# A last stage with the root taken out of the matmul: tokens stationary, weights split in two parts and streamed

## The chip, the cores and the metric

The kernel runs on all 8 cores of one Trainium2 chip, as one program with different data. Each core has its own 65 tokens (64 of the prompt, 1 sample) and reads all the weights. The metric is the device time of the slowest core, in microseconds. Within a core, TensorE (PE) multiplies, ScalarE (ACT) and VectorE (DVE) work elementwise, GpSimd (POOL) gathers pages and SyncE (SP) issues the loads; they run their own instruction queues in order and meet at semaphores.

## The reference

One decoder layer: norm, a combined projection, stick-breaking attention and a chunked gating MLP, an output projection, a SwiGLU FFN, and a last stage, which is what the change touches:

```python
def rmsnorm(x, g):
    xf = x.astype(jnp.float32)
    y = xf * lax.rsqrt(jnp.mean(xf * xf, axis=-1, keepdims=True) + EPS)
    return (y * g.astype(jnp.float32)).astype(x.dtype)

def layer_out(...):
    ...
    f = rmsnorm(h, g_ffn)
    h = h + (jax.nn.silu(f @ w_gate) * (f @ w_up)) @ w_down
    h = h + jax.nn.sigmoid(rmsnorm(h, g_ple) @ w_ple_gate) * (p @ w_ple_proj)
    return h
```

D_MODEL is 2048, D_FF 5632, all data float32. `w_ple_gate` is 2048 x 2048, 16 MB.

## The kernel before, in words

Activations lie feature-major: 128 features on the partitions, 16 blocks of them (KT), 65 tokens (MINE) along the free axis. `h` is 128 x 16 x 65.

**Weights** come in units of 1 MB (128 x 2048), in the fixed order of the list `UNITS`: the projections, the output projection, 88 units of gate and up, 44 of down, and last 16 units `ple`, each holding all 16 row blocks of one column tile of `w_ple_gate`. SP issues one load per unit into 7 slots (`ring` with 3, `late_ring` with 4); a slot is asked for again when the semaphore that `release()` names says that its unit has been used.

**Two ways to multiply.** `plain()` multiplies in float32 with the weight block stationary and the tokens moving, padded from 65 to 112 columns (`wide`). `three()` works on split operands: a high part in float32r (written by ACT, `split_high`, line 551) and a low part, the rest (by DVE, `split_low`, line 770), and adds three products, high x high, high x low and low x high. In the FFN the tokens are stationary there and 512 weight columns move (line 1085). Splitting works in jobs of half a unit (128 x 1024). From the FFN on there are 6 slots for split jobs, `w_hi`, `w_lo`, `w_hi_late`, `w_lo_late` three in each pair; `job_before()` says that job j may overwrite its slot when PE has used job j - 6 (semaphore `job_used`).

**The end of the program before.** After the last FFN job ACT copies the four banks of the down result (65 x 2048) to `down` (line 746). Then for each of 16 tiles: PE transposes it (line 1425), DVE adds it to `h` (line 1019) and multiplies by the norm weights into `hg`, which shares its buffer with `y` (line 1020), ACT squares the new `h` (line 707), and PE adds the squares over the features with a matrix of ones (line 1079). ACT takes the root (lines 555, 556), DVE multiplies `hg` by it into `f` (line 1027). Then 16 column tiles by `plain()` (line 1121): 16 float32 matmuls, ACT's sigmoid (line 754), and DVE's product with `proj` and sum with `h` (lines 1067, 1068). SP writes `y` in four parts. `proj`, the product with `w_ple_proj`, was made ahead of the FFN.

The order on each engine is the order of the code in its block; nothing reorders it.

## Time and profile before

| | us |
|---|---|
| runs | 1020.96, 933.72, 934.41 |
| median | 934.41 |
| the profiled execution's own time | 930.47 |
| its span, slowest core | 928.6 |
| spans of the 8 cores | 921.1 to 928.6 |
| PE busy | 871.3 (94%) |
| weight loads of PE busy | 668.6 (72%) |
| DVE busy | 502.4 (54%) |
| ACT busy | 403.2 (43%) |
| mean DMA rate | 250 GB/s, over 330 in the FFN |

The span goes from the first to the last instruction of a core; the execution's own time has 1.9 us around it. A matmul in float32 stands in the profile as two records, one in float32r as one. Matmuls overlap their neighbours, so the duration of one (0.4 us at 512 columns) is longer than the distance between two starts. Shares are means over stages with different limits; the rows further below are taken from single stages.

### The profile page before, as it was taken

What the parts mean: (1) busy time and instruction counts of PE and PEld (TensorE: products, weight loads), DVE (VectorE), ACT (ScalarE), POOL (GpSimd) and SP (SyncE); (2) the same over time, 40 slices, a digit from 0 to 9 for tenths busy, and PEclk for the clock granted to TensorE, in tenths of its full rate; (3) what the DMA queues carried; (4) which work ended last, traced back from release to release, by engine and by line L of the source; (5) the groups of instructions that cost most, each with busy time, mean ns of one, the idle gap of its engine ahead of it and who ended that gap; (6) DMA issues with size and microseconds to landing.
All of it is one profiled execution on the core that took longest, in us unless ns stands there. A gap on an engine that the chain in (4) does not pass through costs nothing.

```text
span 928.6 us, 12303 instructions; the slowest of 8 cores (921.1 to 928.6 us)
## 1 busy us (share of the span) xinstructions
PE 871.3 (94%) x5128; PEld 668.6 (72%) x5128; DVE 502.4 (54%) x606; ACT 403.2 (43%) x513; POOL 73.3 (8%) x72
## 2 busy tenths in 40 slices
PE   2799999999999999999899999989997999998998
PEld 2599999999788788999555555445553555545898
DVE  5932211122375424222798777778877787785211
ACT  4421111112353200212877666667666676665100
POOL 6950000000022101000000000000000000000000
PEclk9799999999999999999999999999999999998799
DMA  7655455554244465779999999999999999999491
GB/s 222 199 183 184 183 183 183 184 184 184 91 150 125 139 202 158 257 223 256 276 337 339 332 341 337 339 335 336 342 339 336 341 341 335 337 340 342 139 286 49
DMA packets 36647, 231.83 MB, mean 250 GB/s; under 512 B 5808, under 2 KB 6576, under 8 KB 10224
## 3 DMA queue, kind: packets, MB, share of 16 engines
q1 hardware_dynamic: 33696, 222.11, 71.8%
q0 software_dynamic: 2752, 8.93, 3.1%
q8 instruction: 40, 0.66, 0.3%
q14 instruction: 15, 0.12, 0.1%
q10 hardware_dynamic: 144, 0.01, 0.0%
HBM read 229.97 MB, written 1.07 MB: 249 GB/s over the span
## 4 chain that ended last, share of the span: by engine, by line
PE 58%; DMA 29%; DVE 8%; ACT 3%; issue 1%; SPq 0%; ACTq 0%
DMA late_ring<-w_units 20%; PE banks L1085 19%; PE banks L1121 16%; DMA ring<-w_units 9%; PE banks L1113 9%; PE banks L1236 6%; PE banks L1079 4%; DVE x_lo L777 3%; DVE w_lo L770 2%; DVE w_lo_late L770 2%; PE banks L1276 2%; ACT w_hi L551 1%; PE banks L1171 1%; PE banks L1315 1%; PE banks L1152 1%
## 5 line engine op out<-in xcount | busy, mean ns | idle before, releaser
L551 ACT ACTIVATE w_hi<-ring 128x1024 fp32r<-128x1024 f32 x89 | 92.5, 1055 | 100.7 <-PE banks L1276 65.5
L770 DVE TENSOR_TENSOR w_lo<-ring,w_hi 128x1024 fp32r<-128x1024 f32 x89 | 111.7, 1271 | 42.0 <-ACT w_hi L551 41.4
L770 DVE TENSOR_TENSOR w_lo<-late_ring,w_hi 128x1024 fp32r<-128x1024 f32 x75 | 90.2, 1223 | 35.4 <-ACT w_hi L551 34.5
L551 ACT ACTIVATE w_hi<-late_ring 128x1024 fp32r<-128x1024 f32 x75 | 77.4, 1056 | 50.6 <-DMA late_ring<-w_units 43.0
L770 DVE TENSOR_TENSOR w_lo_late<-late_ring,w_hi_late 128x1024 fp32r<-128x1024 f32 x75 | 89.9, 1221 | 15.0 <-ACT w_hi_late L551 14.6
L1121 PE MATMUL banks<-x_mine,ring 128*128 128x112 f32 (+1 forms) x768 | 89.9, 277 | 0.6 <-DVE z L825 0.6
L1121 PEld LDWEIGHTS banks<-x_mine,ring 128*128 128x128 f32 x768 | 88.6, 194 | 0.7 <-DVE z L825 0.7
L551 ACT ACTIVATE w_hi_late<-late_ring 128x1024 fp32r<-128x1024 f32 x75 | 77.1, 1052 | 23.1 <-DMA late_ring<-w_units 18.7
L1085 PE MATMUL banks<-w_hi,f_hi 128*65 128x512 f32 x178 | 72.5, 407 | 7.7 <-DVE w_lo L770 4.4
L1113 PE MATMUL banks<-x_hi,w_hi 128*128 128x258 f32 x256 | 56.7, 304 | 23.6 <-DVE w_lo L770 14.4
L770 DVE TENSOR_TENSOR w_lo_late<-ring,w_hi_late 128x1024 fp32r<-128x1024 f32 x57 | 68.4, 1220 | 13.2 <-ACT w_hi_late L551 13.0
L1085 PE MATMUL banks<-w_hi_late,f_hi 128*65 128x512 f32 x174 | 69.6, 400 | 3.6 <-DVE w_lo_late L770 2.7
L1085 PE MATMUL banks<-w_lo,f_hi 128*65 128x512 f32 x178 | 70.6, 396 | 0.0
L1085 PE MATMUL banks<-w_hi,f_lo 128*65 128x512 f32 x178 | 70.3, 395 | 0.0
L1085 PE MATMUL banks<-w_hi_late,f_lo 128*65 128x512 f32 x174 | 68.5, 393 | 0.0
L1085 PE MATMUL banks<-w_lo_late,f_hi 128*65 128x512 f32 x174 | 68.3, 393 | 0.0
L551 ACT ACTIVATE w_hi_late<-ring 128x1024 fp32r<-128x1024 f32 x57 | 58.7, 1052 | 19.4 <-DMA ring<-w_units 16.0
L1113 PEld LDWEIGHTS banks<-x_hi,w_hi 128*128 128x128 f32 x256 | 41.3, 198 | 26.6 <-issue 15.4
L1113 PE MATMUL banks<-x_hi,w_lo 128*128 128x258 f32 x256 | 53.8, 293 | 0.0
L1113 PE MATMUL banks<-x_lo,w_hi 128*128 128x258 f32 x256 | 53.7, 293 | 0.0
L1085 PE MATMUL banks<-w_hi,x_hi 128*128 128x512 f32 x128 | 52.3, 409 | 0.0
L1085 PE MATMUL banks<-w_hi,x_lo 128*128 128x512 f32 x128 | 50.5, 394 | 0.0
(219 smaller groups left out, 1417.5 us busy)
## 6 DMA issues: line engine op xcount, KB each, us to landing
ring<-w_units SPq DMA_DIRECT2D x115, 1024.0 KB, 11.8
late_ring<-w_units SPq DMA_DIRECT2D x91, 1024.0 KB, 17.9
x_raw<-x_t SPq DMA_DIRECT2D x8, 516.0 KB, 7.4
h<-x_own SPq DMA_DIRECT2D x1, 520.0 KB, 7.0
y_t<-y SPq DMA_DIRECT2D x4, 130.0 KB, 4.3
k_t<-k_ring POOLq DMA_DIRECT2D x8, 32.5 KB, 2.2
w_mix<-w_s_t SPq DMA_DIRECT2D x1, 256.0 KB, 4.8
b_mix<-b_s SPq DMA_DIRECT2D x1, 256.0 KB, 4.5
```

The costliest lines, as they stand in the source:

```text
L551: act.activation(w_high(job), src, ACT.Copy).then_inc(w_hi_done, 1)
L770: dve.tensor_tensor(w_low(job), src, w_high(job), ALU.subtract)\
L777: dve.scalar_tensor_tensor(out=x_lo[:, k, :], in0=x_raw[:, i % X_SLOTS, k % 2, :], scalar=gain_mix[:, k:k + 1], in1=x_hi[:, k, :], op0=ALU ...
L1079: return pe.matmul(dst, ones[:, :], src, start=first, stop=last)
L1085: mm = pe.matmul(acc, s, m, start=first and n == 0, stop=last and n == 2, **kw)
L1113: mm = pe.matmul(k_ps(hd)[:, a, :], w, x[:, k, a * HALF:(a + 1) * HALF], start=k == 0 and n == 0, stop=k == KT - 1 and n == 2)
L1121: mm = pe.matmul(acc, block_of(n, k), moving(k), start=k == 0, stop=k == KT - 1)
L1152: mm = pe.matmul(z_ps[:, c * OWN:(c + 1) * OWN], k_ring[:, hd % K_RING, c * P:(c + 1) * P], q[:, hd, 0:OWN], start=True, stop=True)
L1171: mm = pe.matmul(cum, tri[:, :] if later == c else ones[:, :], soft[:, later, :, :].rearrange("p h n -> p (h n)"), start=later == c, stop= ...
L1236: mm = pe.matmul(acc, block_of(n, t % 2 * HEADS + hd), wide(moving, hd), start=hd == 0, stop=hd == HEADS - 1)
L1276: mm = pe.matmul(vs_ps, xs_pair[:, 2 * k:2 * k + P], w, start=k == 0 and w is w_h, stop=k == KT - 1 and w is w_l)
L1315: mm = pe.matmul(av_ps[:, hd * OWN:(hd + 1) * OWN], v_tok[:, c, hd * P:(hd + 1) * P], z[:, c, hd, :], start=c == 0, stop=c == SLOT_CHUNKS - 1)
```

## The change

The last stage leaves `plain()` and uses `three()`.

- The units `ple` join the list `SPLIT`. Their 32 jobs follow the FFN's in the same 6 slots; four of them (`PLE_AHEAD`) are split in the FFN's loop, four more while the first tile is prepared, the others inside the loop over the tiles. A unit's slot is free when its low part is written.
- ACT copies three banks of the down result, DVE the fourth. PE transposes four tiles into one bank, and DVE adds and multiplies four tiles at a time (128 x 260).
- The matmul no longer waits for the root: `g_hi` and `g_lo` are the split parts of h times its norm weights. For tile m the tokens (65) are stationary, and 128 weight columns move; the result is token-major, 65 x 128.
- The squares of `h` are summed to one value per token by 16 matmuls of one column, behind tile 0. The root is a value per partition there, and ACT applies it as the scale of the sigmoid.
- PE transposes the sigmoid back to feature-major, behind the matmuls of the following tile, and DVE finishes tile m - 2.
- Buffers move so that `g_hi` and `g_lo` lie over data that is no longer used; GpSimd's clearing of the spare columns of `f` goes.

```diff
-SPLIT += [unit for unit in UNITS if unit[0] in ("gate", "up", "down")]
+SPLIT += [unit for unit in UNITS if unit[0] in ("gate", "up", "down", "ple")]
 JOBS = 2 * (HEADS + V_UNITS)
-FFN_JOBS = 2 * len(SPLIT) - JOBS
+PLE_JOBS = 2 * KT
+PLE_FIRST = 2 * len(SPLIT) - PLE_JOBS
+FFN_JOBS = PLE_FIRST - JOBS
+PLE_AHEAD = 4
+GROUPS = KT // 4
...
-    if kind in ("k", "v", "gate", "up", "down"):
+    if kind in ("k", "v", "gate", "up", "down", "ple"):
         return "w_lo_done", 2 * SPLIT.index((kind, i)) + 2
...
@@ scalar engine
-            for job in range(FFN_JOBS):
+            for job in range(FFN_JOBS + PLE_AHEAD):
                 split_high(JOBS + job)
...
-            for a in range(4):
+            for a in range(3):
                 act.wait_ge(job_used, JOBS + FFN_JOBS - 1 + a // 2)
                 act.activation(down[0:MINE, a * 512:(a + 1) * 512], banks[0:MINE, a, :], ACT.Copy).then_inc(down_done, 1)
             act.preload_act_table_set("natural_log_exp_and_others")
-            square_h(1)
-            root_h(1)
+            for a in range(GROUPS):
+                act.wait_ge(hg_done, KT + a + 1)
+                act.activation(g_hi[:, 4 * a:4 * a + 4, :], hg[:, 4 * a:4 * a + 4, :], ACT.Copy).then_inc(f_hi_done, 1)
+            for a in range(GROUPS):
+                act.activation(f[:, 4 * a:4 * a + 4, :], h[:, 4 * a:4 * a + 4, :], ACT.Square).then_inc(h_sq_done, 1)
+            for job in range(PLE_AHEAD, 2 * PLE_AHEAD):
+                split_high(PLE_FIRST + job)
+            act.wait_ge(r_sum_ready, 1)
+            rsqrt(r_own[0:MINE, :], r_own_ps, eps[0:MINE, 0:1], 1.0 / D_MODEL, r_h_done)
+            act.wait_ge(r_h_done, 2)
             for m in range(KT):
-                act.wait_ge(ple_ready, m + 1)
-                if m >= 2:
-                    act.wait_ge(y_done, m - 1)
-                act.activation(gate_sig[:, m % 2, :], tile_ps(m), ACT.Sigmoid).then_inc(sig_done, 1)
+                for job in (2 * PLE_AHEAD + 2 * m, 2 * PLE_AHEAD + 2 * m + 1):
+                    if job < PLE_JOBS:
+                        split_high(PLE_FIRST + job)
+                act.wait_ge(job_used, PLE_FIRST + 2 * m + 2)
+                if m >= 8:
+                    act.wait_ge(sig_turned, m - 7)
+                act.activation(sig_tok(m), gate_ps(m), ACT.Sigmoid, scale=r_own[0:MINE, 0:1]).then_inc(sig_done, 1)
@@ vector engine
+            dve.wait_ge(job_used, JOBS + FFN_JOBS)
+            dve.tensor_copy(down[0:MINE, 3 * 512:], banks[0:MINE, 3, :]).then_inc(down_last, 1)
+            def low_g(a):
+                part = slice(4 * a, 4 * a + 4)
+                dve.wait_ge(f_hi_done, GROUPS + a + 1)
+                dve.tensor_tensor(g_lo[:, part, :], hg[:, part, :], g_hi[:, part, :], ALU.subtract).then_inc(f_lo_done, 1)
+            for a in range(GROUPS):
+                part = slice(4 * a, 4 * a + 4)
+                dve.wait_ge(down_turned, a + 1)
+                chained(dve.tensor_tensor(h[:, part, :], h[:, part, :], down_turned_ps(a), ALU.add), final_done)
+                dve.tensor_tensor(hg[:, part, :], h[:, part, :],
+                                  gain_ple[:, part].unsqueeze(2).to_broadcast([P, 4, MINE]), ALU.mult).then_inc(hg_done, 1)
+                if a:
+                    low_g(a - 1)
+            low_g(GROUPS - 1)
...
             for m in range(KT):
-                dve.wait_ge(sig_done, m + 1)
-                chained(dve.tensor_tensor(y[:, m, :], gate_sig[:, m % 2, :], proj[:, m, :], ALU.mult))
-                dve.tensor_tensor(y[:, m, :], y[:, m, :], h[:, m, :], ALU.add).then_inc(y_done, 1)
+                for job in (2 * PLE_AHEAD + 2 * m, 2 * PLE_AHEAD + 2 * m + 1):
+                    if job < PLE_JOBS:
+                        split_low(PLE_FIRST + job)
+                if m >= 2:
+                    finish(m - 2)
@@ tensor engine
+            def sum_own():
+                pe.wait_ge(h_sq_done, KT + GROUPS)
+                for k in range(KT):
+                    mm = pe.matmul(r_own_ps, f[:, k, :], ones[:, 0:1], start=k == 0, stop=k == KT - 1)
+                mm.then_inc(r_sum_ready, 1)
+            def turn_sig(m):
+                pe.wait_ge(sig_done, m + 1)
+                if m < TILE_BANKS:
+                    pe.wait_ge(final_done, GROUPS)
+                    pe.wait_ge(r_h_done, 2)
+                else:
+                    pe.wait_ge(y_step, m - TILE_BANKS + 1)
+                pe.transpose(sig_turned_ps(m), sig_tok(m), ident[0:MINE, 0:MINE]).then_inc(sig_turned, 1)
             for m in range(KT):
-                if m < TILE_BANKS:
-                    pe.wait_ge(h_done, 2 * KT - TILE_BANKS + m + 1)
-                else:
-                    pe.wait_ge(sig_done, m - TILE_BANKS + 1)
-                plain("ple", m, wide_ps(m), with_f(1, m == 0)).then_inc(ple_ready, 1)
+                for part in range(2):
+                    job = PLE_FIRST + 2 * m + part
+                    pe.wait_ge(w_lo_done, job + 1)
+                    if part == 0 and m >= 4:
+                        pe.wait_ge(sig_done, m - 3)
+                    for b in range(BLOCKS // 2):
+                        k = part * BLOCKS // 2 + b
+                        if m == 0 and k % 4 == 0:
+                            pe.wait_ge(f_lo_done, GROUPS + k // 4 + 1)
+                        w_h, w_l = (w[:, b * P:(b + 1) * P] for w in (w_high(job), w_low(job)))
+                        mm = three(gate_ps(m), (g_hi[:, k, :], g_lo[:, k, :], w_h, w_l), k == 0, k == KT - 1)
+                    mm.then_inc(job_used, 1)
+                if m == 0:
+                    sum_own()
+                else:
+                    turn_sig(m - 1)
+            turn_sig(KT - 1)
```

The queue of ACT at the end of the program before, from the copies of the down result on (`gate_sig` is the sigmoid's result, `h_sq` a tile's squares):

```order
278 L746 ACTIVATE down<-banks 65x512 x4
279 L747 ACT_TABLE_LOAD
280 L707 ACTIVATE h_sq<-h 128x65 x16
281 L555 ACTIVATE r_h<-banks,eps 128x65
282 L556 ACTIVATE r_h<-r_h 128x65
283 L754 ACT_TABLE_LOAD
284 L754 ACTIVATE gate_sig<-banks 128x65 x16
```

And with the change (line 569 is `split_high`; the sigmoid, line 777, writes into `hidden`):

```order
280 L757 ACTIVATE down<-banks 65x512 x3
281 L758 ACT_TABLE_LOAD
282 L761 ACTIVATE g_hi<-y 128x260 x4
283 L763 ACTIVATE f<-h 128x260 x4
284 L569 ACTIVATE w_hi_late<-late_ring 128x1024 x2
285 L569 ACTIVATE w_hi<-ring 128x1024 x2
286 L573 ACTIVATE r_own<-banks,eps 65x1
287 L574 ACTIVATE r_own<-r_own 65x1
288 L569 ACTIVATE w_hi<-ring 128x1024
289 L569 ACTIVATE w_hi_late<-ring 128x1024
290 L777 ACT_TABLE_LOAD
291 L777 ACTIVATE hidden<-banks,r_own 65x128
```

Two splits now stand ahead of each sigmoid for the first twelve tiles, the table load and the first sigmoid behind those of unit 4.

The queue of DVE with the change, after the last splits of the FFN's loop (line 793 is `split_low`, of which eight stand between the parts of `g` and the first product; line 1078 is the copy of the fourth bank):

```order
351 L1078 COPY down<-banks 65x512 [waits job_used]
352 L1088 TENSOR_TENSOR h<-h,banks 128x260 [waits down_turned]
353 L1089 TENSOR_TENSOR y<-h,gain_ple 128x260 [waits final_done]
354 L1088 TENSOR_TENSOR h<-h,banks 128x260 [waits down_turned]
355 L1089 TENSOR_TENSOR y<-h,gain_ple 128x260 [waits final_done]
356 L1083 TENSOR_TENSOR g_lo<-y,g_hi 128x260 [waits f_hi_done]
357 L1088 TENSOR_TENSOR h<-h,banks 128x260 [waits down_turned]
358 L1089 TENSOR_TENSOR y<-h,gain_ple 128x260 [waits final_done]
359 L1083 TENSOR_TENSOR g_lo<-y,g_hi 128x260 [waits f_hi_done]
```

The low part of a group of four stands behind the sum and the product of the next group.

## Rows read from the trace of the kernel before

**Rows 1.** The page's first line.

```profile
span 928.6 us, 12303 instructions; the slowest of 8 cores (921.1 to 928.6 us)
```

**Rows 2.** Windows: start and end, length, busy of each engine, granted clock, DMA share, GB/s.

```profile
840.00:850.00 10.00, 8.98 (x38) 4.71 (x36) 6.64 (x6) 5.58 (x7) 0.00 (x0) 1.00 1.01 339
850.00:860.00 10.00, 7.32 (x34) 5.94 (x34) 5.22 (x23) 5.10 (x14) 0.00 (x0) 0.70 0.76 285
860.00:870.00 10.00, 8.41 (x36) 7.52 (x37) 3.67 (x14) 3.16 (x8) 0.00 (x0) 0.50 0.07 26
```

**Rows 3.** The chain of waits at the end: start us, us, what.

```profile
844.65 1.07 ACT w_hi_late L551
...
847.03 3.00 PE banks L1085 x12
...
853.23 0.07 PE banks L1425
...
864.54 0.27 ACT r_h L556
...
865.74 59.93 PE banks L1121 x512
```

**Rows 4.** Timeline, splits of ACT and DVE in the FFN: start us, us, what.

```profile
800.12 2.01 ACT L551 ACTIVATE w_hi<-late_ring 128x1024 fp32r<-128x1024 f32 x2 [1.91 <-DMA late_ring<-w_units]
801.22 2.36 DVE L770 TENSOR_TENSOR w_lo<-late_ring,w_hi 128x1024 fp32r<-128x1024 f32 x2 [1.56 <-ACT w_hi L551]
...
809.34 2.01 ACT L551 ACTIVATE w_hi<-late_ring 128x1024 fp32r<-128x1024 f32 x2 [0.96 <-DMA late_ring<-w_units]
```

**Rows 5.** Timeline, ACT after the FFN.

```profile
850.05 1.08 ACT L746 ACTIVATE down<-banks 65x512 f32<-65x512 f32 x2 [0.31 <-PE banks L1085]
851.15 1.28 ACT L747 ACT_TABLE_LOAD   x1
```

**Rows 6.** DVE by line and shape: busy us, mean ns, idle before.

```profile
L1045 DVE TENSOR_TENSOR hidden<-silu,banks 65x512 f32<-65x512 f32 x11 | 7.4, 677 | 0.0
...
L1038 DVE TENSOR_TENSOR f_lo<-f,f_hi 128x260 fp32r<-128x260 f32 x4 | 1.7, 430 | 3.2 <-ACT f_hi L721 3.2
```

**Rows 7.** Timeline, ACT's last sigmoid.

```profile
925.70 0.23 ACT L754 ACTIVATE gate_sig<-banks 128x65 f32<-128x65 f32 x1 [3.35 <-PE banks L1121]
```

**Rows 8.** PE by line and shape (stationary, moving): matmuls, then weight loads.

```profile
L1121 PE MATMUL banks<-x_mine,ring 128*128 128x129 f32 x256 | 30.1, 275 | 0.6 <-DVE z L825 0.6
...
L1315 PE MATMUL banks<-z,v_tok 128*128 128x64 f32 x64 | 7.3, 274 | 0.0
...
L1113 PEld LDWEIGHTS banks<-x_lo,w_hi 128*128 128x128 f32 x256 | 41.8, 199 | 0.0
...
L1085 PEld LDWEIGHTS banks<-w_lo,f_hi 128*65 128x65 f32 x178 | 24.2, 136 | 12.9
```

**Rows 9.** Timeline, PE: neighbouring starts of float32r matmuls at three places.

```profile
22.57 0.63 PE L1113 MATMUL banks<-x_lo,w_hi 128*128 128x258 f32 x2
23.00 0.63 PE L1113 MATMUL banks<-x_hi,w_lo 128*128 128x258 f32 x2
...
103.16 0.40 PE L1113 MATMUL banks<-x_hi,w_lo 128*128 128x258 f32 x2
103.40 0.41 PE L1113 MATMUL banks<-x_hi,w_hi 128*128 128x258 f32 x2
...
848.00 0.39 PE L1085 MATMUL banks<-w_lo_late,hidden_hi 128*65 128x512 f32 x1
...
848.23 0.40 PE L1085 MATMUL banks<-w_hi_late,hidden_lo 128*65 128x512 f32 x1
```

**Rows 10.** Windows with PE partly idle, columns as in Rows 2.

```profile
28.00:32.00 4.00, 2.02 (x14) 1.64 (x14) 4.00 (x3) 1.98 (x5) 3.84 (x3) 1.00 0.05 6
...
36.00:40.00 4.00, 2.67 (x16) 2.16 (x16) 4.00 (x3) 1.93 (x4) 3.84 (x3) 0.77 1.04 340
...
440.00:444.00 4.00, 2.63 (x24) 2.45 (x22) 1.85 (x5) 3.34 (x13) 0.00 (x0) 1.00 0.69 262
```

## What the change was predicted to do

> **What bounds the kernel now.** The page comes first: the span is 928.6 us [rows 1], and the profiled execution as a whole took 930.47 us. The windows of the end come next [rows 2]. Up to 850 the DMA share is 1.01: the FFN is bound by its weights. From 850 on it falls, to 0.07 past 860, no engine is full, and PE's granted clock goes from 1.00 (2.4 GHz) to 0.50 (1.2 GHz). The chain of waits names the pieces [rows 3]: last FFN matmul done at 850.03, then copies, transposes, squares and sums in turn, the root's second half at 864.54, the scaling, and from 865.74 one unbroken PE stretch of 59.93 us for 16 tiles. After its end, 925.67, the core needs 2.9 us more. The change acts on these three pieces alone; the first 850 us issue the same work in the same order, and I cost them at nothing.
>
> **The change, part by part.** I keep one clock, that of the profiled execution.
>
> 1. *From the last FFN matmul to the first gate matmul.* ACT and DVE now split the first two units of the last stage (four jobs) before ACT copies the down result. Units arrive 3.07 us apart (three of them from 800.12 to 809.34, [rows 4]) and the last FFN unit was there at 844.65 [rows 3], so the two land at about 847.7 and 850.8. ACT ends the fourth job two splits later (2.01 us for a pair, [rows 4]), at 852.8, and its three copies take 1.6 us more [rows 5]. DVE ends the fourth low part at 852.8 + 1.2 = 854.0 (2.36 for a pair, [rows 4]) and its copy of the last bank, costed as the 65x512 product (677 ns, [rows 6]), at 854.7; the transposes of the first three groups fit before that. Each group of four tiles then costs DVE two 128x260 operations and one for the low part, 0.43 us each [rows 6]. The first low part stands behind the second group: 854.7 + 4 x 0.43 + 0.43 = 856.9 for the first gate matmul. That is 8.8 us before the 865.74 of now. Bounds: 854.8 if both units are there when ACT is free (the loads of all seven slots have nearly ended at 860, where the DMA share drops to 0.07 [rows 2], so they may be early), 858.5 if the groups wait for each other. The sixteen interleaved sums, the wait for the root and the scaling are off this path.
>
> 2. *Price of one gate matmul.* Now 16 tiles are 512 records in 59.93 us [rows 3], two records for each fp32 product: 3.75 us a tile, the first at half clock. The new tile is 16 blocks x 3 products = 48 one-record matmuls, 65 tokens stationary, 128 columns moving. No row has one: the narrowest such fp32r matmul has 258 columns. Its starts are 120 ns apart (0.24 us for two), those of 512 columns 230 ns [rows 9]. Both are columns / 2.4 GHz plus 13 to 17 ns, so 128 columns give 53 + 14 = 67 ns, 3.2 us a tile. Weight loads agree: 136 ns for 65 columns against 188 to 199 for 128 is 0.83 to 1.0 ns a column, 54 to 65 ns for 65, which hides beside the other [rows 8]. Lower bound 56 ns (no fixed part): 2.7 us a tile. Upper bound from the nearest shape, the plain fp32 product with 129 columns: 2 x 117.6 = 235 ns, 11.3 us a tile [rows 8]. I take 67 since type, stationary width and record count are those of the first two rows. At half clock it is 108 ns (two of 258 columns in 0.43 us, [rows 9]), 5.2 us a tile.
>
>    The Trainium skill, "TensorE: Matmul & The Clock Gate", section "Back-to-back issue gap", speaks against this: it gives about 81 ns for a sustained pair of weight load and 128-column matmul, which would make 3.9 us a tile and add 11 us. The page's 131 ns for 512 columns is not what the trace shows (230 ns, [rows 9]).
>
> 3. *A new wait on PE, which the diff hides.* There are six slots of split weights, so ACT's split of job j waits until PE has used job j - 6. In iteration m ACT splits jobs 2m+8 and 2m+9 and only then takes sigmoid m; job 2m+9 needs job 2m+3, the end of tile m+1. PE, behind tile m+1, transposes sigmoid m and can't go on to tile m+2 before. So after each of tiles 1 to 12 PE stands while ACT makes one split and one sigmoid. Queued behind that transpose are 48 matmuls whose weights are long ready; behind ACT's wait stands the very sigmoid that PE needs. Price: drain of the last matmul about 0.2, split 1.05 [rows 4], sigmoid of 128 columns 0.3 to 0.35 (0.23 at 65, [rows 7], and 0.08 to 0.12 for the rest and the scale operand), two hand-overs and the transpose 0.25 (a transpose that is ready takes 0.07, [rows 3]): 1.8 us. Bounds 1.4 and 2.2. For m = 12 to 15 ACT has no splits, and nothing stands.
>
> 4. *The root.* It is 16 sums of one column, 32 records behind tile 0, costed as those of 64 columns, 114 ns [rows 8]: 3.6 us (2 at least, with loads of 65 columns). The squares on ACT (4 x 0.4) are done before tile 0 ends. The second table load of 1.28 us [rows 5] now stands between split 9 and sigmoid 0, so the first stall is 3.1 us.
>
> 5. *What is beside other work.* DVE has 2.36 us for two splits [rows 4] and about 0.5 for two short operations, 2.9 us per tile, and DMA 3.07, both under the 5.0 us period; unit 11 is asked for at about 872 and needed some 25 us later. Had the stall not been there, these two would be nearly the bound at 3.2.
>
> Sum: tile 0 from 856.9 at half clock to 862.1; root sums to 865.7; tile 1 to 868.9; stall to 872.0; eleven times 3.2 + 1.8 = 55.0, to 927.0; tiles 13 to 15 with two transposes 9.8, to 936.8; last sigmoid, its transpose and the rest 3.2 (2.9 of now and 0.3), to 940.0. That is 11.4 us over the span of 928.6, so 941.9 for the profiled execution. The median of the three runs, 934.4, lies 3.9 above the profiled one; on it the change gives 945.8. I say **945 us**, 1.1% slower. The stage itself, from its first matmul, grows from 60 to 80 us; the gap before it gives 9 back.
>
> **Rivals.**
>
> - *The weight load doesn't hide under so short a stream.* Load and matmul in series are 54 + 53 = 107 ns, by the slopes of [rows 8, 9]; that is 15 x 48 x 40 ns = 29 us more: 974, and half of it 959. Against: plain fp32 records of 64 to 129 columns take 114 to 118 ns beside loads of 128 columns [rows 8], so loads do overlap there. Chance 0.12. The Trainium skill's 81 ns (the section named above) is a mild form of this, and would give 956.
> - *The clock falls in the stalls.* Tiles of 3.2 us with pauses of 1.8 are a looser stream than any long one here. For it: with PE busy 2.0 of 4 us in short bursts the clock held 1.00 from 28 on and then fell, 0.77 over 36 to 40 [rows 10]. Against: from 440 to 444 PE was busy 2.63 of 4 us at 1.00 [rows 10], and my pattern is busy 3.2 of 5. All 15 tiles at half clock cost 2.0 us each, 30 us: 975; every other one 960. Chance 0.15.
> - *Narrow fp32r matmuls cost what plain fp32 costs.* That is the upper bound of point 2 and the rival on the slower side that decides most: 8.1 us a tile, 15 x 8.1 and 8 or more for tile 0, about 130 us: 1075. It passes 2% slower from about 77 ns a matmul on. No row under 258 columns speaks against it. Chance 0.10.
> - *The stall is not there, or is covered.* The change then does what its words say: 12 x 1.8 us less, 924, down to 918 with 60 ns matmuls and early units. Against: the order of ACT's queue. Chance 0.12; more than 2% faster 0.04 in all.
>
> **How the numbers follow.** My case, 938 to 955, has 0.48; the 0.03 left over is for what I don't see. A measurement of this kernel tells apart about 2%, here 915.7 and 953.1. Faster is the end of the last rival, 0.04. Slower takes the first three rivals but for their mildest forms, 0.33, and 0.03 of my own case: 0.36. Within 2% is left with 0.60. The range 928 to 975 holds my case, most of the last rival's slower half and the first two rivals; outside are the fp32 price and the stall-free end.
>
> **What would show it.** In the changed profile: first gate matmul near 857; starts of neighbouring 128-column matmuls 67 ns apart, a tile 3.2 us; after tiles 1 to 12 an idle time of PE of about 1.6 us each that ends with ACT's sigmoid, while ACT's last split waited for PE; the last four tiles without it; granted clock 1.00 from tile 1 on; DMA share near 0.6 in the stage. The forecast is wrong if the tile takes over 4 us, if the clock stands at 0.50 past 875, or if PE runs from tile to tile without idling.

## The result and the profile after

The changed kernel took 945.31 us in the median of four runs (942.26 to 947.72), the kernel before 934.25 (four runs, 933.72 to 1020.96). The ratio is 1.0122, with a 95% interval of 1.0088 to 1.0156: slower, by less than 2%. On a second chip it came out at 1.0043 (1.0011 to 1.0076). Some executions of a kernel show a lower granted clock on a die and take longer, as that 1020.96; ratios with an interval leave them out.

All rows of this section are of the changed kernel's profiled execution, which took 942.26 us. The page's first lines:

```profile
span 940.2 us, 12885 instructions; the slowest of 8 cores (930.9 to 940.2 us)
...
PE 864.8 (92%) x5400; PEld 660.5 (70%) x5400; DVE 534.4 (57%) x615; ACT 435.0 (46%) x536; POOL 73.1 (8%) x71
```

The span is 11.6 us longer than the 928.6 of [rows 1]. PE is busy less in total, so the time is in its pauses. The timeline of PE on the slowest core (start, duration, what, and in brackets what ended the idle time) gives the end of the FFN, the transposes of the down result and the first gate matmul:

```profile
852.32 0.40 PE L1127 MATMUL banks<-w_hi_late,hidden_lo 128*65 128x512 f32 x1
856.68 2.26 PE L1461 MATMUL banks<-ident,down 65*128 65x65 f32 x16 [3.96 <-ACT down L757]
860.27 0.34 PE L1127 MATMUL banks<-w_hi,g_hi 128*65 128x128 f32 x1 [1.33 <-DVE g_lo L1083]
```

Then the chain of waits from there to the end:

```profile
854.14 1.06 ACT w_hi L569
...
860.27 5.51 PE banks L1127 x48
865.78 2.15 PE banks L1468 x32
867.93 2.99 PE banks L1127 x48
871.00 1.06 ACT w_hi_late L569
872.07 1.28 ACT L777
...
874.15 5.29 PE banks L1127 x48
...
885.82 2.94 PE banks L1127 x48
888.84 1.06 ACT w_hi_late L569
889.89 0.26 ACT hidden L777
890.20 0.28 PE banks L1479
890.48 2.94 PE banks L1127 x48
...
930.64 0.08 PE banks L1479
```

A tile (x48) is 2.93 us. From 885.82 to 890.48 one period is 4.66: the tile, then ACT's split of a job, ACT's sigmoid, and PE's transpose of it, in turn, and only then the next tile. The unbroken PE stretch of [rows 3] has become a relay of two engines. Where no split is left, the transpose is ready and takes 0.08.

The timeline of ACT in the same place shows why the split is in the chain:

```profile
888.84 1.06 ACT L569 ACTIVATE w_hi_late<-late_ring 128x1024 fp32r<-128x1024 f32 x1 [0.40 <-PE banks L1127]
889.80 0.35 ACT L777 ACTIVATE hidden<-banks,r_own 65x128 f32<-65x128 f32 x1
```

This is the second split of the iteration; it waits for PE to end its tile. The sigmoid that PE asks for next had its matmuls done one tile earlier, at 884.1; it only stands behind that split. The waits of the stage (engine and line, what it waited for, us in total, times, longest):

```profile
PE banks L1479 <- ACT hidden L777: 19.3, 13, 2.9
ACT w_hi L569 <- PE banks L1127: 15.9, 12, 1.9
```

Both engines wait for each other. Windows, with columns as in [rows 2]:

```profile
850.00:860.00 10.00, 4.98 (x28) 3.32 (x26) 7.88 (x11) 7.34 (x10) 0.00 (x0) 0.80 1.00 339
...
880.00:890.00 10.00, 6.39 (x98) 6.11 (x98) 5.34 (x7) 5.43 (x8) 0.00 (x0) 1.00 0.52 170
```

The units still arrive at full rate while PE stands for the down result. From 880 to 890 no engine is busy over 64% and the DMA share is 0.52; in the windows behind it PE is at 69 to 71%, and from 900 on the DMA share is 0.10 and less. The granted clock is 1.00 in spite of the pauses. Two tiles ran at the lower level, the first (5.51) and that of 874.15 (5.29).

Where the 11.6 us come from, by the two profiles:

| piece | before | after | difference |
|---|---|---|---|
| last FFN matmul done at | 850.03 | 852.72 | +2.7 |
| from there to the first gate matmul | 15.7 | 7.6 | -8.2 |
| first gate matmul to PE's last | 59.9 | 76.4 | +16.4 |
| from there to the end | 2.9 | 3.6 | +0.6 |

The first row is open. The cores lie 7 us apart there in either kernel: ACT's first copy of the down result starts at 842.5 to 849.2 over the cores before, at 849.9 to 856.6 in this execution of the changed kernel, but two of its splits now stand ahead of that copy and the second waits for a unit. With the same order of work ahead of the copies, experiment e11 below has it at 846.0 to 850.9, on another chip.

### The profile page after: what moved, and what is told of

Same layout as the page of the kernel before. It is cut to its first block, busy times and chain, and to the rows that moved or that the text cites. A ratio compares the mean times of both kernels' runs of the same rounds, so it can differ in the third digit from the quotient of the medians.

```text
span 940.2 us, 12885 instructions; the slowest of 8 cores (930.9 to 940.2 us)
## 1 busy us (share of the span) xinstructions
PE 864.8 (92%) x5400; PEld 660.5 (70%) x5400; DVE 534.4 (57%) x615; ACT 435.0 (46%) x536; POOL 73.1 (8%) x71
## 4 chain that ended last, share of the span: by engine, by line
PE 59%; DMA 28%; DVE 6%; ACT 5%; issue 2%; SPq 0%; ACTq 0%
PE banks L1127 26%; DMA late_ring<-w_units 20%; PE banks L1163 9%; PE banks L1155 9%; PE banks L1278 6%; DMA ring<-w_units 6%; PE banks L1121 3%; DVE w_lo L793 2%; DMA x_raw<-x_t 2%; ACT w_hi L569 2%; DVE w_lo_late L793 2%; PE banks L1318 2%; DVE x_lo L800 1%; ACT w_hi_late L569 1%; PE banks L1213 1%
## 5 line engine op out<-in xcount | busy, mean ns | idle before, releaser
L569 ACT ACTIVATE w_hi<-ring 128x1024 fp32r<-128x1024 f32 x95 | 98.6, 1054 | 109.3 <-PE banks L1318 65.5
L793 DVE TENSOR_TENSOR w_lo<-ring,w_hi 128x1024 fp32r<-128x1024 f32 x95 | 118.8, 1266 | 51.3 <-ACT w_hi L569 50.8
L793 DVE TENSOR_TENSOR w_lo<-late_ring,w_hi 128x1024 fp32r<-128x1024 f32 x86 | 103.5, 1223 | 40.9 <-ACT w_hi L569 40.0
L793 DVE TENSOR_TENSOR w_lo_late<-late_ring,w_hi_late 128x1024 fp32r<-128x1024 f32 x84 | 101.0, 1222 | 26.5 <-ACT w_hi_late L569 26.2
L569 ACT ACTIVATE w_hi<-late_ring 128x1024 fp32r<-128x1024 f32 x86 | 88.8, 1056 | 58.5 <-DMA late_ring<-w_units 40.5
L569 ACT ACTIVATE w_hi_late<-late_ring 128x1024 fp32r<-128x1024 f32 x84 | 86.3, 1052 | 34.1 <-DMA late_ring<-w_units 24.7
L793 DVE TENSOR_TENSOR w_lo_late<-ring,w_hi_late 128x1024 fp32r<-128x1024 f32 x63 | 75.8, 1222 | 20.0 <-ACT w_hi_late L569 19.5
L569 ACT ACTIVATE w_hi_late<-ring 128x1024 fp32r<-128x1024 f32 x63 | 65.1, 1053 | 26.4 <-DMA ring<-w_units 15.0
## 6 DMA issues: line engine op xcount, KB each, us to landing
ring<-w_units SPq DMA_DIRECT2D x115, 1024.0 KB, 11.6
```

The lines of the kernel that those rows point to most:

```text
L569: act.activation(w_high(job), src, ACT.Copy).then_inc(w_hi_done, 1)
L793: dve.tensor_tensor(w_low(job), src, w_high(job), ALU.subtract)\
```

## The experiments

**The theory:** the stage is slower because ACT's second split of each iteration can't start before PE has ended tile m + 1, and sigmoid m, which PE needs before tile m + 2, stands behind it. **Rivals:** the pauses belong to something else (the clock, DMA, the small matmul's price); and, for the size of the tile, that the weight load stands in series with the short stream, or that narrow float32r matmuls cost what plain float32 does. The last two fall by the profile alone: a tile of 48 matmuls in 2.93 us is 61 ns each, neither 107 nor 235. How far the load is from deciding was tested by e6, e7, e9 and e10.

The kernels e1 to e4 ran on one chip. There the kernel before took 952.1 us (7 runs, 949.8 to 963.0). In all its executions, and in those of the four, the mean granted clock of the cores was 0.87 to 0.94. Medians on that chip are compared, and there is no interval for them; a difference of a few microseconds between two of them is not taken as shown. The changed kernel itself did not run there.

### e1, e11: the sigmoid ahead of the splits on ACT

```diff
             for m in range(KT):
+                act.wait_ge(job_used, PLE_FIRST + 2 * m + 2)
+                ...
+                act.activation(sig_tok(m), gate_ps(m), ACT.Sigmoid, ...).then_inc(sig_done, 1)
                 for job in (2 * PLE_AHEAD + 2 * m, 2 * PLE_AHEAD + 2 * m + 1):
                     if job < PLE_JOBS:
                         split_high(PLE_FIRST + job)
-                act.wait_ge(job_used, PLE_FIRST + 2 * m + 2)
-                ...
-                act.activation(sig_tok(m), gate_ps(m), ACT.Sigmoid, ...).then_inc(sig_done, 1)
```

> The changed kernel with one swap in ACT's queue: sigmoid m stands ahead of the two splits of unit m+4 and no longer behind them. Theory (the queue order makes the stall: split 2m+9 waits for the end of tile m+1, the sigmoid stands behind it, PE's transpose behind that): PE's pauses of 1.7 us after tiles 1 to 12 go, tiles follow each other in 3.0 to 3.1 us, the first pause of 3.2 us and the half clock of tile 2 (2.3 us) go too. Sum 3.1 + 11 x 1.65 + 2.3 = 23.5 us less than the changed kernel, about 922 us, ratio to the kernel before 0.985 to 0.992. Rival (DVE's 2.9 us and the loads' 3.07 us per tile are the real period as soon as the stall goes): tiles of 3.3 us or more, a new idle time of PE that ends with DVE's low part, 8 to 16 us less. Rival (the pauses are the price of the hand-over between the engines, whatever the order): less than 5 us.

Measured: 932.3 us (6 runs, 930.9 to 936.1), 2.1% under the kernel before on that chip, more than the 0.985 to 0.992 that was expected. The same kernel ran again on another chip, where before took 927.83:

> The changed kernel with the sigmoid ahead of the splits, once more, beside the kernel before on the chip of this call. The time of the version with all three edits was 0.985 of before on the second chip, this one's 0.979 on the first. Theory: it is the order in ACT's queue that counts, the earlier start and the early table are worth less than what can be measured: ratio 0.978 to 0.990, tiles 2.9 to 3.2 us with 0.08 us between them. Rival: without the other two edits it stays 3 us or more behind the 0.985.

Measured: 913.37 us (912.92 to 915.97), ratio 0.9797 (0.9718 to 0.9875). The chain of waits of that run, slowest core:

```profile
867.12 0.09 PE banks L1479
867.21 3.20 PE banks L1127 x48
```

PE goes from tile to tile; between them stands the transpose alone, as long as it is when its input is ready. The stage lasts from 855.42 to 910.49, 55.1 us in place of 76.4. Two windows of this run, columns as before:

```profile
870.00:880.00 10.00, 10.00 (x153) 10.00 (x151) 8.20 (x11) 7.12 (x9) 0.00 (x0) 0.81 0.84 279
890.00:900.00 10.00, 10.00 (x168) 10.00 (x166) 8.98 (x14) 8.06 (x11) 0.00 (x0) 1.00 0.05 16
```

A part of the gain can be handed back: from 867 to 884 the granted clock of this core is 0.81 and a tile takes 3.20 us in place of 2.92. Only cores 4 and 5 had this; the other six ran their tiles from the third on in 2.90 to 2.94. In the profiles of e1, e2 and e5, without the stall too, all 8 cores had some tiles of 3.20. In those of the changed kernel and of e3, with the stall, none had, but two cores of e4, with the stall, ran the whole stage so (below).

What follows: the order of one loop on ACT is worth 2.5 to 3.3% of the kernel (0.980 against the 1.0043 and 1.0122 of the changed kernel, each on its own chip), and without the stall the rest of the change is a gain of 2% (interval 1.2 to 2.8%); this version beats both kernels. On one and the same chip, e1 is 18.5 us below e3, which keeps the twelve pauses.

### e2: the transpose one tile later on PE

```diff
                 if m == 0:
                     sum_own()
-                else:
-                    turn_sig(m - 1)
+                elif m >= 2:
+                    turn_sig(m - 2)
+            turn_sig(KT - 2)
             turn_sig(KT - 1)
```

> The changed kernel with ACT's queue as it is, and PE's transpose of sigmoid m moved behind tile m+2 instead of tile m+1. Theory: ACT's split and sigmoid of 1.4 us then lie beside a tile of 2.9 us, so the same pauses go from the other side: 18 to 23 us less than the changed kernel, as with the swap on ACT. If it were the split itself that is late (weights not ready), moving the transpose would change nothing and only the swap on ACT would help, or neither.

Measured: 933.1 us (931.8 to 933.9), what e1 had on that chip. The chain of waits on core 6 shows tiles without a pause:

```profile
870.26 2.92 PE banks L1127 x48
873.18 0.08 PE banks L1479
873.26 2.92 PE banks L1127 x48
```

ACT's order is as in the changed kernel here; only what PE waits for was moved. Two edits on different engines that break the same cycle give the same time, so the cycle is the cause, and neither the split's nor the sigmoid's own work.

### e3, e4: the first stall, and the copies earlier

e3 loads the sigmoid's table right behind the root:

```diff
             act.wait_ge(r_h_done, 2)
+            act.activation(early_sig[0:MINE, :], r_own[0:MINE, :], ACT.Sigmoid)
```

> The changed kernel with a sigmoid of one column right behind the root, so that the table load of 1.28 us lies beside tile 1; its result is not used. Theory: the pause behind tile 1 falls from 3.2 to 1.7 us, 1.3 to 1.5 us less. What happens to tile 2 tells about the clock: six or more of the eight cores ran it at half clock (5.29 us and not 2.94) after the pause of 3.2 us. If that pause let the clock fall, tile 2 takes 2.9 to 3.0 us on all cores and the sum is 3.7 us less; if the clock falls because of the whole sparse stretch since the FFN's end, tile 2 stays at 5.3 us on most cores and only 1.3 us are won. Ratio to the kernel before 1.007 to 1.012.

Measured: 950.8 us (948.0 to 952.9). The chain of waits on core 6, at the place of the long first stall:

```profile
860.64 4.41 PE banks L1129 x48
...
865.13 1.06 ACT w_hi_late L570
866.19 0.26 ACT hidden L779
...
866.77 2.92 PE banks L1129 x48
```

The pause behind tile 1 is 1.72 us in place of 3.23, and tile 2 took 2.92 to 2.94 on all 8 cores, where the changed kernel had 5.29 on five (the expectation says six or more). On the same chip, e4, which keeps the table load in the stall, has a tile 2 of 4.1 to 5.3 us on six of the eight. So on this chip the slow tile 2 came only with the long pause, though not on every core. What e3 is worth in the kernel's time stays open; on its slowest core (3) the root, behind four splits of ACT, comes at 877.97, after tile 1 has begun at 877.26.

e4 splits only two jobs ahead of the copies, instead of four:

```diff
+PLE_EARLY = 2
-            for job in range(FFN_JOBS + PLE_AHEAD):
+            for job in range(FFN_JOBS + PLE_EARLY):
                 split_high(JOBS + job)
...
-            for job in range(PLE_AHEAD, 2 * PLE_AHEAD):
+            for job in range(PLE_EARLY, 2 * PLE_AHEAD):
                 split_high(PLE_FIRST + job)
```

> The changed kernel with two jobs (unit 0) split ahead of the copies of the down result instead of four; the jobs of unit 1 are split behind the low parts. Theory: ACT's copies no longer wait for unit 1 to land. In the profile of the changed kernel they started at 856.05, 3.3 us after the last FFN matmul at 852.7, behind a wait of 1.9 us for the load and 1.9 us of splits. They start 3 us earlier, tile 0 too, and the whole is 2.5 to 3.5 us less. Rival: tile 1, whose weights are now split behind eight more operations, waits for them and gives 1 to 2 us back; or the first matmul is bound by DVE's chain and moves by 1 us only.

Measured: 956.2 us (5 runs, 955.4 to 967.9), 5.4 more than e3 and 4.1 more than the kernel before on that chip. The chain of waits on core 6:

```profile
859.93 0.41 ACT f L764
860.34 0.95 ACT w_hi L570
...
864.12 1.90 ACT w_hi L570 x2
...
868.46 1.28 ACT L778
869.75 0.37 ACT hidden L778
...
870.54 5.29 PE banks L1128 x48
```

Six splits stand between the squares (`f`) and the root, two more and the table between the root and sigmoid 0. The work that left one side of the copies came back on the other, ahead of something that PE waits for. But this run does not tell whether an earlier copy pays. Of the 5.4 us to e3, some 4 are what e3 itself saves (1.5 in the first pause, 2.4 in tile 2), an estimate from the rows above; the rest is within what such medians leave open. And on this chip there was nothing to gain: from the last FFN matmul to the first gate matmul e3 has 2.97 to 2.98 us on five of its cores already, its slowest among them, and e4 has 2.97 to 2.98 on seven. The units had landed. In the changed kernel's own profile, where they had not, that gap is 6.5 to 7.6 us on all cores, and there e4 was not run. The forecast gain was thus not put to the test, and the rival is not shown either.

This core also shows the lower clock under the pauses; its tiles took 3.22 us to the end. A window:

```profile
890.00:900.00 10.00, 7.08 (x103) 6.79 (x102) 5.63 (x8) 4.82 (x7) 0.00 (x0) 0.81 0.58 211
```

### e5, e0: all three, beside the changed kernel

e5 is e1, e3 and e4 together, with the root behind six splits:

```diff
-            for job in range(PLE_AHEAD, 2 * PLE_AHEAD):
+            for job in range(PLE_EARLY, 6):
                 split_high(PLE_FIRST + job)
             act.wait_ge(r_sum_ready, 1)
             rsqrt(...)
             act.wait_ge(r_h_done, 2)
+            act.activation(early_sig[0:MINE, :], r_own[0:MINE, :], ACT.Sigmoid)
+            for job in range(6, 2 * PLE_AHEAD):
+                split_high(PLE_FIRST + job)
```

> The changed kernel as it is, on the chip of this call, so that the other kernels of the call have it beside them. From its first timing 1.2% slower than the kernel before, ratio 1.009 to 1.016. On the chip where the four kernels before this were timed, the granted clock of whole stages was 0.81 and the kernel before took 952 us. There the FFN is bound by PE and not by DMA, the units of the last stage have long landed, and the new stage, whose pauses kept its clock at 1.00, should lose less: ratio 1.000 to 1.010.

> Three edits at once on the changed kernel: sigmoid m ahead of the splits of unit m+4; the sigmoid's table loaded right behind the root by a one-column sigmoid whose result is not used; only unit 0 split ahead of the copies of the down result, and the root taken behind six splits instead of eight, because in the run with the copies alone moved ahead ACT's six splits stood between the squares and the root and made the root late (876.2 against 874 us of tile 1's end). Theory: the first edit is worth about 20 us as before, the others at most 3 together: ratio to the kernel before 0.970 to 0.982. Rival: with the stall gone the earlier start is lost again in ACT's queue, and the time is that of the first edit alone, 0.979.

Measured on one chip, where before took 937.34 (7 executions) and the changed kernel 940.8 (5): ratio 1.0043 (1.0011 to 1.0076), below the first range that e0 expected and inside its second, that for a chip with a lower clock; e5 923.6 (4 runs, 922.8 to 924.9), ratio 0.9848 (0.9808 to 0.9889), a little above the 0.970 to 0.982 expected.

One reason why the changed kernel loses less here can be read from e0, its slowest core, at the end of the FFN:

```profile
857.90 0.43 PE L1127 MATMUL banks<-w_hi_late,hidden_lo 128*65 128x512 f32 x1
861.31 0.25 PE L1127 MATMUL banks<-w_hi,g_hi 128*65 128x128 f32 x1 [1.57 <-DVE g_lo L1083]
```

The gap is 2.98 us, and 2.97 to 2.98 on the four cores of that die, where the first profile has 6.5 to 7.6: the FFN ends later there, the units have landed, and ACT's copies wait for none. So the gain of the change in the gap depends on how far the weights are ahead of PE.

The chain of waits of e5, slowest core:

```profile
868.77 1.51 PE banks L1132 x24
...
872.51 1.04 ACT w_hi L571
...
874.13 2.91 PE banks L1132 x48
```

The twelve pauses are gone, but half a tile after the root PE stands from 870.3 on, and its next tile is at 874.13, behind a split of ACT. The edit of e1 alone gave 0.980 on its chip, so the two others are not shown to add anything; the earlier copy again had a gap of 3.0 us to start from.

### e8: the other half of the change alone

The kernel before with groups of four tiles and the root off the path, but still plain float32 with the weights stationary:

```diff
-            for m in range(KT):
-                add_to_h(1, m, down_turned, tile_ps(m), gain_ple)
-            scale_f(1)
+            for a in range(4):
+                ...
+                chained(dve.tensor_tensor(h[:, part, :], h[:, part, :], down_turned_ps(a), ALU.add), final_done)
+                dve.tensor_tensor(f[:, part, :], h[:, part, :], gain_ple[...], ALU.mult).then_inc(f_done, 1)
...
+                dve.tensor_tensor(gate_sig[:, m % 2, :], tile_ps(m), r_h[:, :], ALU.mult).then_inc(scaled_done, 1)
```

> The other half alone, on the kernel before: transposes, sums and products in groups of four, the root off the path (applied by DVE to the matmul's result ahead of the sigmoid, squares summed behind tile 0), but the plain float32 matmul with weights stationary, nothing split. Theory (the gain of the change lies in the gap, the loss in the stage): the gap from the last FFN matmul to the first gate matmul falls from 15.7 to about 3.2 us, the sums cost 3.6 us, the stage stays at 3.6 us a tile, so 8 to 10 us less than before, ratio 0.989 to 0.992. Rival (the split stage is the better one once its stall is gone): the version with the sigmoid ahead of the splits, 0.979, stays clearly below this one, by the difference of 3.6 and 3.0 us a tile times 15, 9 us.

Measured: 928.73 us (two executions, 927.8 and 929.7) beside 937.34, so about 0.9% less, as expected (0.989 to 0.992); no interval. The chain of waits, slowest core:

```profile
844.97 12.27 PE banks L1101 x50
...
860.73 6.75 PE banks L1137 x32
867.48 3.53 PE banks L1095 x32
871.01 53.65 PE banks L1137 x480
```

From the FFN's end (857.24) to the first gate matmul are 3.5 us in place of 15.7. The sums in the middle of the stage, 3.53, make it 63.9 long in place of 59.9, so by the profile the two together are worth 8.2. The regrouping and the root off the path are the gain of this change as it stands, and that needs neither the split nor the tokens as the stationary side. Once the stall is gone the split stage is a gain of its own: e5 is 5 us below e8 on this chip, and the stage of e11 takes 55.1 us beside the 59.9 of the kernel before.

### e6, e7, e9, e10: how near the weight load is

All four are the changed kernel with another shape of the gate matmul. e6, e9 and e10 make 128, 127 and 96 columns stationary (the 65 tokens and what lies behind them in the buffer, whose result is not used), and in them PE waits for all four low parts of `g` before tile 0, not for one after the other; e7 keeps 65 and moves 64 columns at a time, twice as often, and its sums are not the full ones.

```diff
-                        mm = three(gate_ps(m), (g_hi[:, k, :], g_lo[:, k, :], w_h, w_l), k == 0, k == KT - 1)
+                        mm = three(banks[:, m % 4, 0:P], (g_all[:, k * MINE:k * MINE + P],
+                                   g_all[:, (KT + k) * MINE:(KT + k) * MINE + P], w_h, w_l), k == 0, k == KT - 1)
```

(e6; e9 and e10 with 127 and 96 in place of P.) And e7:

```diff
+                        for a in range(2):
+                            half = slice(a * P // 2, (a + 1) * P // 2)
+                            mm = three(gate_ps(m)[:, half], (g_hi[:, k, :], g_lo[:, k, :], w_h[:, half], w_l[:, half]), ...)
```

> The changed kernel with 128 stationary columns in the gate matmuls instead of 65 (the columns behind the tokens of one block are those of the next, their result rows are not used). The stream of 128 columns is unchanged. If the weight load bounds a pair when it is longer than the stream, a matmul takes 107 to 118 ns instead of 61, a tile 5.1 to 5.6 us instead of 2.94, the span grows by 15 x 2.3 = 35 us. If loads of any width hide behind the stream, the tile stays at 2.9 to 3.0 us.

> The changed kernel with each gate matmul cut into two of 64 moving columns (two sums side by side in a bank, so the sums are not the full ones; only the time counts). 65 stationary columns as before, 96 matmuls per tile. If the stream bounds a pair, two halves cost 2 x (27 + 8) = 70 ns, a tile 3.3 us; if the load of 65 columns (54 ns by its slope) and not the stream sets the 61 ns, two halves cost 2 x 61 = 122 ns, a tile 5.8 us. The span grows by 6 or by 45 us.

> The gate matmuls with 127 stationary columns. With 128 a matmul took 213 ns (three in 0.64 us, a tile 10.25 us), four cycles of 2.4 GHz for each moving column and far above the 107 ns of the load, while 65 stationary columns give 61 ns. If the width of the load sets it in proportion (or a slower load path), 127 columns cost the same 210 ns. If exactly the full width is a case of its own, 127 columns fall to the load's 107 to 115 ns, a tile 5.2 to 5.6 us, span about 975 to 985 us.

> The gate matmuls with 96 stationary columns. In proportion to the load at 0.83 ns a column: 80 to 88 ns a matmul, tile 3.9 to 4.2 us, span about 957 us. If everything above 64 or so columns took the slow price of 128, 65 would have too, so a price near 160 ns (in proportion to 213 at 128) would mean a slow load path that grows with the width, and 213 ns a threshold between 65 and 96.

Measured, one execution each:

| kernel | stationary, moving | us | one tile | ns a matmul | ns a stationary column |
|---|---|---|---|---|---|
| changed, full clock | 65, 128 | 945.3 | 2.93 | 61 | |
| changed, tile 2 at 0.50 | 65, 128 | | 5.29 | 110 | 1.70 |
| e7 | 65, 64 | 1059.7 | 10.52 (96) | 110 | 1.69 |
| e10 | 96, 128 | 1016.6 | 7.69 | 160 | 1.67 |
| e9 | 127, 128 | 1054.7 | 10.25 | 213 | 1.68 |
| e6 | 128, 128 | 1062.4 | 10.25 | 213 | 1.67 |

The kernels ran on different chips, which is little beside these differences. The prices that I expected were those of the full clock. The 210 ns of e9 and the 160 of e10 had been named, but as signs of a slow load path or of a threshold in the width, which is not what the profiles show. A window of e6 (core 3), then one of e7 (core 7), columns as before:

```profile
890.00:900.00 10.00, 7.29 (x35) 7.30 (x35) 1.84 (x2) 3.68 (x4) 0.00 (x0) 0.50 0.30 105
```

```profile
890.00:900.00 10.00, 8.54 (x79) 8.41 (x78) 2.45 (x2) 2.37 (x3) 0.00 (x0) 0.50 0.10 42
```

PE is busy for 73 to 85% of these windows, and the granted clock is 0.50, as in those of e9 and e10. The price is then one line through five points: 1.67 to 1.70 ns for each stationary column, whether 64 or 128 columns move, which is twice the lower slope of [rows 8] (0.83). So load and stream overlap and the longer one sets the pace: in series, e7's pair would be 108 + 53 = 161 ns, and it is 110. At the full clock 65 columns are an estimated 54 ns (65 x 0.83), about the 53 of the stream (128 columns at 2.4 GHz): the changed kernel stands just where the two are equal.

Why the clock stayed down is only in part settled. Not because of the pauses: the last three tiles of each have none. Chain of waits of e10:

```profile
987.69 7.68 PE banks L1132 x48
995.37 0.13 PE banks L1484
995.50 7.68 PE banks L1132 x48
1003.18 0.13 PE banks L1484
1003.31 7.69 PE banks L1132 x48
```

That is 23 us without a gap, still 160 ns a matmul. The changed kernel, e1 and e11 had left the lower level for good by tile 3, with the same pauses or none. The common trait of the four is that the load is clearly the longer part of the pair. The plain float32 stage of e8 has 128 stationary columns too, and ran at 1.00 (window of core 3):

```profile
870.00:880.00 10.00, 10.00 (x92) 10.00 (x91) 1.40 (x7) 2.63 (x6) 0.00 (x0) 1.00 0.48 175
```

so the trait alone does not explain it. What 96 to 128 stationary columns of float32r cost at the full clock was not measured, since none ran at it.

## Why the prediction was right, and where it was not

The forecast was 945 with a range of 928 to 975, against 945.3 measured; the profiled span was to be 940.0 and is 940.2. That close a hit is partly luck: terms with errors of 1 to 4 us cancelled.

- **The new wait (point 3)** is the step that carries the sign, and it held: after each of tiles 2 to 12 a pause of 1.72 us (forecast 1.8), with split, sigmoid and transpose in the order named; the first, with the table load, 3.2 (forecast 3.1). e1, e2 and e11 show it to be the cause, by taking it away at either end. The stage came to 76.4 us and not 80, by the terms below.
- **Price of a matmul (point 2):** 61 ns, not 67; 2.93 us a tile, not 3.2. The fixed part, taken from the wider shapes as 14 ns, is 8 here. Over the tiles at full clock that is 3.8 us too much. Tile 0 at half clock took 5.5 (5.2). The lower bound of 56 ns was called one without a fixed part; without it 128 columns are 53 ns.
- **The first gate matmul (point 1)** was to come at 856.9 and came at 860.27. Unit 1 landed at 854.1, not 850.8: the step of 3.07 us per unit [rows 4] was carried over from the FFN, but the last FFN matmul itself was 2.7 late too. This is the step of the sum that missed by most, and why the core was later is open. The gap itself shrank by 8.2, forecast 8.8. The bound of 854.8, for units that have landed, allowed a gap of 4.8 us; e0 has 2.98 on its slowest core.
- **The root (point 4):** 2.15 us against 3.6. I costed sums of one column by those of 64 columns with loads of 128; the lower bound I had named was the right row.
- **A term that was missing:** tile 2 at half clock, 5.29 against 2.93, on five of the eight cores, after the pause of 3.2 us. I had the clock as a rival for all tiles, not for the one behind the long pause. One of the signs that I had named for a wrong forecast, a clock at 0.50 past 875, was thus there until 879.4; it cost 2.1 us against the forecast, not the 30 of that rival.
- Together, against the forecast: +3.4 (first matmul), +2.1 (tile 2), +0.3 (tile 0), +0.1 (first pause) and +0.4 (tail) late, -3.8 (the other 14 tiles), -1.4 (root) and -0.9 (eleven pauses) early: 0.2, as the spans have it.

**The rivals.** Load in series: refuted at 65 columns (61 ns), and by e7 and e10. The price of plain float32: refuted. The stall not there: refuted, and e1 and e11 show what it would have been; 924 was worked out from 12 x 1.8, and e11 is 14.5 us under its kernel before, which for 934 would be about 920, between the 924 and the 918 that were named. The clock: true for one tile here. But e6, e7, e9 and e10 show that the neighbouring shapes fall into it altogether and cost 70 to 120 us, so its chance of 0.15 was for a real danger, even if its reason, the pauses, was not the one that acts.

The Trainium skill, "TensorE: Matmul & The Clock Gate", section "Back-to-back issue gap", has about 81 ns for a pair of load and 128-column matmul. The trace does not agree at 65 stationary columns: a tile of 48 takes 2.93 us, 61 ns each, and the 956 us that this rule would have given did not come. The section "LDWEIGHTS (loading the stationary operand)" of the same page prices a load at its columns / 1.2 in ns; at the lower clock the runs show twice that, 110, 160 and 213 ns for 65, 96 and 128.

## What to carry to other kernels

When work that frees a slot and work that the consumer needs share one in-order queue, ask for each element of the queue what it waits for: an element that waits for the end of the consumer's next step must not stand ahead of what the consumer needs to begin it. Such a cycle is not visible in busy shares (in the window from 880 they are 64% for PE, 54% for ACT, and the DMA share is 0.52, all with room); it shows as two engines that wait for each other in turns, and moving either end by one place removes it. And before costing a matmul, compare its load (an estimated 0.83 ns a stationary column at the full clock, 1.67 measured at half) with its stream: where they are about equal, a wider stationary side or a shorter stream can cost much more than its columns, by the granted clock (96 columns in place of 65: 71 us).

## What the runs showed of the hardware that was not expected

- A float32r matmul of 128 moving columns beside a load of 65 goes at 61 ns, the fixed part being 8 ns, less than the 13 to 17 of the wider shapes.
- Loads of 65 to 128 columns with short float32r streams ran the whole stage at a granted clock of 0.50, even with PE busy without a gap for 23 us; plain float32 with 128 stationary columns ran at 1.00.
- A granted clock of 0.81 (tiles of 3.20 us) came for part of the stage on all 8 cores of e1, e2 and e5, all without pauses, but on only two cores of e11, both of one die whose other two were granted 1.00; with pauses it came on none of the changed kernel and on two of e4. So it goes with unbroken work more often, but pauses do not exclude it.
- The same pause of 3.2 us was followed by a tile at half clock on five cores and by one at full clock on three.
- The gap between the FFN and the last stage was 6.5 to 7.6 us on one chip and 2.98 on four cores of another, for the same kernel: it depends on whether the next units have landed when PE ends.
